# First stage in HGRN's token order with twelve value tiles in it, and the first output's raw weights on SyncE's queue

## The chip, the cores and the metric

One Trainium2 chip, all 8 cores, one program per core on its own data: no exchange between cores. The metric is the device time of the slowest core in microseconds, as a median of runs. Engines: PE is TensorE, DVE VectorE, ACT ScalarE, POOL GpSimd (its queue issues transfers that cast f32 to bf16), SP SyncE (its queue issues transfers that do not).

## The reference, cut to what matters

Two layers over 2560 tokens of width 1024 on each core: 2048 latent tokens (tiles 0 to 15 of 128) and 512 context tokens (tiles 16 to 19).

```
h = rmsnorm(x) * (1 + scale) + shift          # scale, shift, gate = Linear(SiLU(cond))
layer 0: q, z_fwd, z_bwd, v, g | q, k, v, g = h @ w_in_even
         o_a = HGRN2 both directions (4 heads), rmsnorm, * silu(g)
         o_b = neighbourhood / context attention (8 heads), * silu(g)
         x = x + gate * (concat(o_a, o_b) @ w_out_even)
layer 1: conv, bidirectional RG-LRU, * silu(g); x = x + gate * (y @ w_out_odd); final rmsnorm
```

The value rows `v` of HGRN for a token tile are `h[tile] @ w_in_even[:, 1536:2048]`. Context keys and values (`o_k`, `o_v`) are also outputs.

## The kernel before

The plan is seven parts in order: `pre`, `hgrn`, `attn`, `out` 0, `rg`, `out` 1. Every engine has a program written out by hand in which each part is a list of steps; semaphores (`sg[...]`, `up` and `at`) order them. An engine works its own steps strictly in order. After `pre` and after `hgrn` all engines meet (drain and `phase_end`).

**`pre`** (`PRE_STEPS`): four column blocks of layer 0's `w_mod` (`W`, two halves of 1 MB each on SP's queue; VectorE casts one half, ScalarE the other, TensorE multiplies them with SiLU(cond)) and ten pairs of x tiles (`X`, 1 MB each). ScalarE squares and sums each tile (`rms`, L991 and L993), VectorE scales it (`scale_rows`) into one of eight `xn` buffers, TensorE transposes it (`turn_tile`, 8 transposes of 128x128 per tile, L632) into PSUM banks 4 to 7. After four tiles `turned` writes a 512-token group of `hT`: ScalarE chunks 0 to 3 (L1001), VectorE chunks 4 to 7. The order of tiles is 0, 1, ... 19. `turned` starts when the last modulation block is through. Pool waits for `fm(15)`, the end of that block, then issues `load_w(0)` (`hv`, 512 columns of `w_in_e`, 1 MB as bf16) and `load_w(1)` (head 0's four slices of 128 columns).

**`hgrn`**: `HG_PLACE` gives every step of a head a time; `hgrn_steps` sorts them, heads 8500 apart, and each engine takes its own kinds in that order. TensorE: `V(i)` makes the value rows of tile `i` (8 matmuls of 128x512, L672), `Z`, `Q`, `G` are the other projections (`mm8`, L620), `TR` transposes, `KV` chunk states, `ATT`, `O`, `SS`. Their results go through three banks in turn (`HG_BANKS`), and each turn waits until the result three turns back is taken. ScalarE: `VE(i)` copies the values to `vsb` (L1030), `TH`, `LN`, `EX` make the decays. VectorE: `SC` scans (L1320), `K`, `QD`, `KD` (L1473), `CH` (chain of chunk states). All 20 `V` lie in head 0's time. There are two weight slots: `hv` has slot 0, head 0 slot 1, head 1 slot 0 again. So Pool waits for the last `V` and then loads head 1.

**`attn`**: 52 steps, 13 per head pair: `P` (context), then four blocks of `C` (cached keys) and two `R` (local rows R0 to R7). `S` makes scores (L839 for R), `A` adds the bias on VectorE, `E` is Exp on ScalarE, `PV` multiplies with the values; `D` and `Y` end a block and write `yT` (`at_y(m)`). Between them run the projections of the next head pair; in steps 44 to 51 the last are the context rows `N` for `o_k` and `o_v` (L800), which ScalarE copies into one of two `stage` buffers and SP stores; the copy waits for the store two before it. From step 45 on VectorE does one `gated` per step: `woutg[0][k] = raw[k] * gate`, which waits for raw weights `wout` k. Pool's order at the end is:

```
weights(2); weights(3)                 # 3: kv 1, waits for Q(3,3)
wait at_s, at_add of step 38; wait at_y(14)
load_bare(pool, 0)                     # 4 x 512 KB as bf16
wait Q(3,3); load_wout(pool, 0, k) for k in 0..7    # 8 x 512 KB f32 into hT's latent columns
wait N(0,3); load_w(rg 0); wait N(1,3); load_w(rg 1)
```

`Q(3,3)` is the last read of the latent columns. SP's order there: `load_gate(0, 0)`, then the eight stores with `load_gate(0, 1)` and `first_x` among them.

Of the kernel before, what the change touches and what calls it, by code (L numbers as in the profile page):

```python
# [7 lines left out]
AF = mybir.ActivationFunctionType  # L8
# [77 lines left out]
def build_once(book, whole):  # L86
# [102 lines left out]
    def lay(ph):  # L189
# [4 lines left out]
        if kind == "pre":  # L194
            L.raw = [LA.f32(2048).rearrange("p (k n) -> p k n", k=4) for _ in range(4)]
            L.wm = [LA.bf16(8 * 512).rearrange("p (k n) -> p k n", k=8) for _ in range(2)]
            L.silub = LA.bf16(16).rearrange("p (k c) -> p k c", c=2)
            L.xin = [LA.f32(2048).rearrange("p (j n) -> p j n", j=2) for _ in range(3)]
            L.junk = LA.bf16(1024)
            L.xn = [LA.bf16(1024) for _ in range(8)]  # L200
            L.stats = LA.f32(40)
        if kind == "hgrn":
            L.vsb = yT_all[:, 4:8, :].rearrange("p k t -> p (k t)").rearrange("p (i d) -> p i d", d=512)
# [154 lines left out]
    def hgrn_steps():  # L358

        placed = []  # L360
        for what, places in HG_PLACE.items():
            for key, at in places.items():
                if what in ("V", "VE"):
                    placed.append((at, (what, key)))
                    continue
                for h in range(4):
                    if what in ("Z", "TH", "LN", "SC", "EX", "K", "AB", "Q", "QD"):
                        piece = (what, (key[0], h, key[1]), *key[2:])
                    elif what == "I":
                        piece = (what, h)  # L370
                    else:
                        piece = (what, key[0], h, *key[1:])
                    placed.append((at + h * HG_PERIOD, piece))
        return [piece for at, piece in sorted(placed, key=lambda x: x[0])]
# [177 lines left out]
    PRE_STEPS = [("W", 0, 0), ("X", 0), ("W", 0, 1), ("X", 1), ("W", 0, 2), ("X", 2), ("W", 0, 3)]  # L552
    PRE_STEPS += [("X", n) for n in range(3, 10)]
    PRE_W = [x for x in PRE_STEPS if x[0] == "W"]

# [38 lines left out]
    def out_loaded(l, k):  # L594
        return sg[f"wout{k}" if l == 1 else f"wout_early{k}"]

# [18 lines left out]
    def pe_program(pe):  # L615
# [7 lines left out]
        def turn_tile(p, i, L):  # L623
            l = 0 if plan[p] == ("out", 0) else None
            n = i if l is None else out_place(l, i)
            q.wait_ge(*sg["xn"].at((p, i)))
            if n >= 4 and n % 4 == 0:
                before = i // 4 - 1 if l is None else OUT_TILES[l][n - 4] // 4
                q.wait_ge(*sg["hT_act"].at((p, before)))
                q.wait_ge(*sg["hT_dve"].at((p, before)))  # L630
            for k in range(8):
                ins = pe.transpose(out=out_turned(k)[:, 128 * (i % 4):128 * (i % 4 + 1)], in_=L.xn[n % len(L.xn)][:, 128 * k:128 * (k + 1)], identity=ident_b)  # L632
            ins.then_inc(*sg["xnT"].up((p, i)))

        def pre(p, L):
            def W(l, cb):
# [4 lines left out]
                for jj in range(4):  # L641
# [5 lines left out]
                    ins.then_inc(*sg["mod_mm"].up((l, j)))  # L647

            for x in PRE_STEPS:
                if x[0] == "W":  # L650
                    W(*x[1:])
                elif x[1] >= 1:
                    turn_tile(p, 2 * x[1] - 2, L)
                    turn_tile(p, 2 * x[1] - 1, L)
            turn_tile(p, 18, L)
            turn_tile(p, 19, L)

        def hgrn(p, L):
# [9 lines left out]
            def V(i):  # L668
                wait_w(q, ("hv",))
                bk, w = turn("V", i), wslot["hv",]  # L670
                for k in range(8):
                    ins = pe.matmul(bk, lhsT=hT_all[:, k, i * 128:(i + 1) * 128], rhs=w[:, k, :], start=k == 0, stop=k == 7)  # L672
                ins.then_inc(*sg["hg_vmm"].up(i))

# [312 lines left out]
    def act_program(act):  # L987
# [16 lines left out]
        def pre(p, L):  # L1004
            def W(l, cb):
# [5 lines left out]
                act.activation(out=L.wm[cb % 2][:, 4:8, :], in_=L.raw[2 * (n % 2) + 1], func=AF.Copy).then_inc(*sg["wm_act"].up((l, cb)))  # L1011

            for x in PRE_STEPS:
                if x[0] == "W":
# [3 lines left out]
                if jp >= 3 and jp % 2 == 1:  # L1018
                    turned(p, 0, (jp - 3) // 2)
                q.wait_ge(*sg[pre_xsem(jp)].at((p, jp)))  # L1020
                for i in (2 * jp, 2 * jp + 1):
                    rms(p, i, pre_x(L, jp)[:, i % 2, :], L.junk, L.stats[:, 2 * i:2 * i + 1])
            turned(p, 0, 4)

# [280 lines left out]
    def dve_program(dve):  # L1305
# [25 lines left out]
        def scale_rows(p, i, xt, L):  # L1331
# [3 lines left out]
            q.wait_ge(*sg["rstd"].at((p, i)))  # L1335
            if plan[p] == ("out", 0):
                n = out_place(0, i)
                if n >= len(L.xn):
                    q.wait_ge(*sg["xnT"].at((p, OUT_TILES[0][n - len(L.xn)])))
            else:  # L1340
                n = i
                if i >= len(L.xn):
                    q.wait_ge(*sg["xnT"].at((p, i - len(L.xn))))
            ts(L.xn[n % len(L.xn)], xt, rstd, ALU.mult).then_inc(*sg["xn"].up((p, i)))

        def pre(p, L):
# [22 lines left out]
            for x in PRE_STEPS:  # L1369
# [9 lines left out]
                if jp >= 3 and jp % 2 == 1:  # L1379
                    turned(p, 0, (jp - 3) // 2)  # L1380
                if jp >= 1:
                    for i in (2 * jp - 2, 2 * jp - 1):
                        scale_rows(p, i, pre_x(L, jp - 1)[:, i % 2, :], L)
            for i in (18, 19):
                scale_rows(p, i, pre_x(L, 9)[:, i % 2, :], L)
            turned(p, 0, 4)

# [415 lines left out]
    def pool_program(pool):  # L1803
# [9 lines left out]
        def pre(p, L):  # L1813
            q.wait_ge(*sg["fm"].at((0, 15)))
            load_w(0)
            load_w(1)

# [3 lines left out]
        def attn(p, L):  # L1821
# [36 lines left out]
            weights(2)  # L1858
            weights(3)
            q.wait_ge(*sg["at_s"].at((at_step(2, "R", 7), 1)))  # L1860
            q.wait_ge(*sg["at_add"].at((at_step(2, "R", 7), 1)))
            q.wait_ge(*sg["at_y"].at(14))
            load_bare(pool, 0)
            q.wait_ge(*sg["at_x"].at(("Q", 3, 3)))
            for k in range(4):
                load_wout(pool, 0, k)
            for k in range(4, 8):
                load_wout(pool, 0, k)
            q.wait_ge(*sg["at_x"].at(("N", 0, 3)))
# [68 lines left out]
    def sp_program(sp):  # L1938
        q = Once(sp)

        def pre(p, L):
            for x in PRE_STEPS:
                if x[0] == "X":
                    jp = x[1]
                    if 3 <= jp < 6:
                        q.wait_ge(*sg["xn"].at((p, 2 * jp - 5)))
                    if jp >= 6:
                        q.wait_ge(*sg["wm_act" if jp % 2 else "wm_dve"].at((0, 2 + (jp - 6) // 2)))
                    sp.dma_start(out=pre_x(L, jp), in_=xall[256 * jp:256 * (jp + 1), :].rearrange("(j p) n -> p j n", p=128)).then_inc(*sg[pre_xsem(jp)].up((p, jp), 16))
                    continue  # L1950
# [22 lines left out]
        def attn(p, L):  # L1973
# [33 lines left out]
            for slot in range(2):  # L2007
                q.wait_ge(*sg[f"gate_out{slot}"].at(AT_GATES[2 + slot]))
            load_gate(sp, 0, 0, "gate_t0")
            for n in range(8):  # L2010
                which, i = n // 4, n % 4
# [198 lines left out]
```

## Time and profile before

| | us |
|---|---|
| median of 3 runs (lowest, highest) | 1325.45 (1322.82, 1325.57) |
| the profiled execution | 1328.04 |
| its span on core 5, the slowest | 1326.5 |
| spans of the 8 cores | 1290.9 to 1326.5 |
| busy, core 5: PE, DVE, ACT, POOL | 933.9, 897.2, 861.3, 132.9 |

Starts are counted from the first instruction of the core. `pre` ends at 89.5 us, `hgrn` at about 480, `attn` at 802. A row of a timeline merges neighbouring instructions of one line and gives in brackets how long the engine was idle before and what released it. L numbers are lines of the kernel; a helper has one line for all its callers.

### The profile page before, as it was taken

Reading aid. Unit: us, or ns where it says so; the run is one execution under the profiler, and the core shown is the slowest. Engines: PE = TensorE matmul, PEld = TensorE weight load, DVE = VectorE, ACT = ScalarE, POOL = GpSimd, SP = SyncE. Lnnn points to the kernel's source line nnn. Section 1 sums busy time; section 2 is a strip of 40 time slices with the busy share of each in tenths; the row PEclk is TensorE's granted clock in tenths of the full one; section 3 lists DMA queues with packets and bytes.
Section 4 is the critical chain, followed back from the end, with each engine's and each line's share of the span. In section 5 each row is a group of like instructions: output and inputs, shape, how many; then the busy total and the mean of one; then the engine's idle time right before and its main releaser. Section 6 shows DMA issues by size and latency. Waiting matters only on the chain.

```text
span 1326.5 us, 20305 instructions; the slowest of 8 cores (1290.9 to 1326.5 us)
## 1 busy us (share of the span) xinstructions
PE 933.9 (70%) x6481; PEld 448.1 (34%) x6481; DVE 897.2 (68%) x1401; ACT 861.3 (65%) x1254; POOL 132.9 (10%) x138
## 2 busy tenths in 40 slices
PE   0358968577685659888888748997655676554797
PEld 0233433333343324444444314542222232221343
DVE  2446668888788623445454437665898998888986
ACT  4577879698796724464656524456888877889142
POOL 0100000001001060212000200001122101110000
PEclk9999989799787789899999979998778987778788
DMA  9960030303004075869320599681222022014865
GB/s 286 239 123 5 9 33 7 38 1 37 9 6 37 1 119 64 97 94 95 61 34 1 86 216 238 202 252 17 21 20 20 1 20 20 5 32 101 296 223 221
DMA packets 114135, 112.35 MB, mean 85 GB/s; under 512 B 69040, under 2 KB 91760, under 8 KB 113520
## 3 DMA queue, kind: packets, MB, share of 16 engines
q0 software_dynamic: 81584, 34.09, 22.2%
q1 hardware_dynamic: 32448, 76.97, 18.3%
q8 instruction: 55, 0.90, 0.3%
q14 instruction: 48, 0.39, 0.1%
HBM read 116.77 MB, written 24.15 MB: 106 GB/s over the span
## 4 chain that ended last, share of the span: by engine, by line
PE 37%; DVE 23%; issue 15%; ACT 12%; DMA 10%; POOLq 1%; DVEq 1%; POOL 1%; SPq 0%; ACTq 0%
DVE phase L1317 11%; PE psum L908 10%; PE psum L804 8%; PE psum L620 7%; DVE phase L1309 5%; DVE phase L1320 3%; DMA phase<-w_mod 3%; PE psum L672 3%; DMA o_k<-phase 3%; DMA phase<-xall 2%; ACT phase L1102 2%; PE psum L948 2%; ACT phase L1275 1%; DVE persist L1309 1%; ACT phase L1183 1%
## 5 line engine op out<-in xcount | busy, mean ns | idle before, releaser
L620 PE MATMUL psum<-persist 128*128 128x512 bf16 x1280 | 327.8, 410 | 126.2 <-ACT phase L1260 93.6
L1309 DVE TENSOR_TENSOR phase<-psum,phase 128x512 f32<-128x512 f32 (+4 forms) x220 | 149.5, 695 | 131.1 <-ACT phase L1185 60.0
L620 PEld LDWEIGHTS psum<-persist 128*128 128x128 bf16 x1280 | 129.4, 104 | 304.2 <-issue 190.6
L804 PE MATMUL psum<-persist 128*128 128x512 bf16 x640 | 154.6, 391 | 27.6 <-POOLq L1934 10.2
L908 PE MATMUL psum<-phase,persist 128*128 128x512 bf16 x640 | 155.0, 405 | 2.3 <-DVE phase L1309 2.3
L1317 DVE SCALAR_TENSOR_TENSOR phase<-phase,psum 128x128 f32<-128x128 f32 x304 | 105.1, 346 | 38.6 <-PE psum L708 7.7
L991 ACT ACTIVATE phase<-phase 128x1024 bf16<-128x1024 f32 x60 | 63.2, 1054 | 98.1 <-DVE phase L1309 87.8
L1317 DVE SCALAR_TENSOR_TENSOR phase<-psum,persist,phase 128x256 bf16<-128x256 f32 (+4 forms) x131 | 107.2, 862 | 12.3 <-ACT phase L1068 4.0
L1317 DVE SCALAR_TENSOR_TENSOR phase<-phase 128x512 bf16<-128x512 f32 (+3 forms) x84 | 97.0, 1182 | 17.1 <-ACT phase L1252 12.7
L1167 ACT ACTIVATE phase<-phase 128x768 bf16<-128x768 f32 (+1 forms) x64 | 50.1, 789 | 87.4 <-DVE phase L1309 85.1
L1309 DVE TENSOR_TENSOR phase<-phase 128x2560 f32<-128x2560 f32 (+6 forms) x61 | 81.4, 1345 | 28.8 <-ACT phase L1275 26.8
L804 PEld LDWEIGHTS psum<-persist 128*128 128x128 bf16 x640 | 60.2, 100 | 103.8 <-issue 45.9
L1102 ACT ACTIVATE phase<-phase 128x128 bf16<-128x128 f32 x304 | 93.8, 390 | 0.3
L908 PEld LDWEIGHTS psum<-phase,persist 128*128 128x128 bf16 x640 | 65.0, 103 | 84.0 <-issue 38.7
L1248 ACT ACTIVATE phase<-psum,persist 128x1024 f32<-128x1024 f32 x64 | 68.7, 1116 | 22.6 <-PE psum L948 22.5
L1811 POOL DMA_DIRECT2D persist<-w_in_e x35 | 31.3, 908 | 516.8 <-PE psum L620 286.7
L1320 DVE TENSOR_TENSOR_SCAN phase<-phase 128x528 f32<-128x528 f32 (+2 forms) x80 | 68.4, 900 | 16.1 <-ACT phase L1055 16.1
L1320 DVE TENSOR_TENSOR_SCAN phase<-phase,persist 128x2048 f32<-128x2048 f32 x16 | 71.7, 4484 | 1.7
L948 PE MATMUL psum<-phase 128*128 128x512 bf16 x160 | 49.6, 425 | 11.3 <-DVE phase L1317 4.6
L1908 POOL CAST phase<-phase 128x512 bf16<-128x512 f32 (+1 forms) x15 | 32.6, 2175 | 229.8 <-DVE phase L1317 229.8
L632 PE MATMUL psum<-persist,phase 128*128 128x128 bf16 x320 | 31.2, 263 | 26.2 <-DVE phase L1313 14.8
L1170 ACT ACTIVATE phase<-psum 128x1024 bf16<-128x1024 f32 x40 | 38.7, 1021 | 8.7 <-PE psum L819 8.1
(145 smaller groups left out, 1393.0 us busy)
## 6 DMA issues: line engine op xcount, KB each, us to landing
phase<-xall SPq DMA_DIRECT2D x20, 1024.0 KB, 14.2
xres<-phase SPq DMA_DIRECT2D x10, 1024.0 KB, 9.2
phase<-xres SPq DMA_DIRECT2D x10, 1024.0 KB, 11.7
y_all<-phase SPq DMA_DIRECT2D x10, 1024.0 KB, 5.7
phase<-w_mod SPq DMA_DIRECT2D x8, 1024.0 KB, 16.9
persist<-w_in_e POOLq DMA_DIRECT2D x32, 256.0 KB, 10.3
persist<-w_mod POOLq DMA_DIRECT2D x11, 512.0 KB, 9.0
phase<-pm SPq DMA_DIRECT2D x4, 1280.0 KB, 8.8
```

The lines of the kernel that those rows point to most:

```text
L620: ins = pe.matmul(out, lhsT=w[:, k, c0:c0 + n], rhs=rhs_of(k), start=k == 0, stop=k == 7)
L672: ins = pe.matmul(bk, lhsT=hT_all[:, k, i * 128:(i + 1) * 128], rhs=w[:, k, :], start=k == 0, stop=k == 7)
L804: ins = pe.matmul(bk, lhsT=w[:, k, c0:c0 + 128], rhs=hT_all[:, k, t0:t0 + 512], start=k == 0, stop=k == 7)
L908: ins = pe.matmul(out_bank(l, i, half), lhsT=yT_all[:, k, 128 * i:128 * (i + 1)], rhs=L.woutg[c][:, k, 512 * half:512 * (half + 1)], start ...
L948: pe.matmul(bk[:, 512 * h:512 * (h + 1)], lhsT=L.gw[c % 2][:, 2 * d + gt, :], rhs=L.xcb[:, RG_BLOCKS[b]], start=True, stop=True).then_inc( ...
L991: act.activation(out=junk, in_=xt, func=AF.Square, accum_out=ssq).then_inc(*sg["ssq"].up((p, i)))
L1102: act.activation(out=dst, in_=src, func=AF.Identity, scale=L.dec[si][d][:, n:n + 1]).then_inc(*sg["hg_M"].up((si, h, d, j)))
L1167: act.activation(out=L.P[hh][n % 2][:, 0:w], in_=L.sb[hh][:, 0:w], func=AF.Exp).then_inc(*sg["at_p"].up((n, hh)))
L1248: act.activation(out=(a, u)[gt][:, 1024 * h:1024 * (h + 1)], in_=rg_pair(rg_turn("G", c, 5 * d + i)), func=AF.Tanh, scale=0.5, bias=gbh[:, ...
L1309: return dve.tensor_tensor(out=out, in0=in0, in1=in1, op=op)
L1317: return dve.scalar_tensor_tensor(out=out, in0=in0, scalar=s, in1=in1, op0=op0, op1=op1)
L1320: return dve.tensor_tensor_scan(out=out, data0=d0, data1=d1, initial=initial, op0=ALU.mult, op1=ALU.add)
```

## The change

- `pre` takes the tiles in the order `PRE_TILES`: 16 to 19, 12 to 15, 8 to 11, 4 to 7, 0 to 3.
- The first twelve of them get their values in `pre`: after the transposes of pair `jp >= 4` TensorE makes two value tiles into banks 0 and 1, each when the copy of the tile two before is done; ScalarE copies them after its `rms` steps from pair 5 on. `hgrn` keeps tiles 0 to 7 at their places; its turns are counted anew.
- Pool issues `load_w(0)` at once, and `load_w(1)` after ScalarE's `turned` of the second group.
- At the end of attention the bare weights are issued before `kv` 1, and the raw weights go from Pool's queue to SP's, behind the first gate and ahead of the stores.

```
+    PRE_TILES = [16, 17, 18, 19] + [t for g in (3, 2, 1, 0) for t in range(4 * g, 4 * g + 4)]
+    PRE_V = PRE_TILES[0:12]
+    def pre_v_bank(i):
+        return banks[PRE_V.index(i) % 2]
...
@@ hgrn_steps
         for key, at in places.items():
             if what in ("V", "VE"):
-                placed.append((at, (what, key)))
+                if key < 8:
+                    placed.append((at, (what, key)))
...
@@ TensorE; before, the body of V in hgrn
+        def value(i, bk):
+            wait_w(q, ("hv",))
+            w = wslot["hv",]
+            for k in range(8):
+                ins = pe.matmul(bk, lhsT=hT_all[:, k, i * 128:(i + 1) * 128], rhs=w[:, k, :], start=k == 0, stop=k == 7)
+            ins.then_inc(*sg["hg_vmm"].up(i))
...
@@ TensorE, pre
+            def V(n):
+                i = PRE_V[n]
+                q.wait_ge(*sg["hT_act"].at((p, i // 4)))
+                q.wait_ge(*sg["hT_dve"].at((p, i // 4)))
+                if n >= 2:
+                    q.wait_ge(*sg["hg_taken_act"].at(("V", PRE_V[n - 2])))
+                value(i, pre_v_bank(i))
...
+                    turn_tile(p, PRE_TILES[2 * jp - 2], L)
+                    turn_tile(p, PRE_TILES[2 * jp - 1], L)
+                    if jp >= 4:
+                        for n in (2 * jp - 8, 2 * jp - 7):
+                            V(n)
...
@@ ScalarE, pre
+            def VE(n):
+                i = PRE_V[n]
+                q.wait_ge(*sg["hg_vmm"].at(i))
+                act.activation(out=L.vsb[:, i, :], in_=pre_v_bank(i), func=AF.Copy).then_inc(*sg["hg_taken_act"].up(("V", i)))
...
                 if jp >= 3 and jp % 2 == 1:
-                    turned(p, 0, (jp - 3) // 2)
+                    turned(p, 0, PRE_TILES[2 * jp - 6] // 4)
...
+                if jp >= 5:
+                    VE(2 * jp - 10)
+                    VE(2 * jp - 9)
+            VE(10)
+            VE(11)
+            turned(p, 0, 0)
...
@@ Pool, pre
         def pre(p, L):
-            q.wait_ge(*sg["fm"].at((0, 15)))
             load_w(0)
+            q.wait_ge(*sg["hT_act"].at((p, 3)))
             load_w(1)
...
@@ Pool, attn
             weights(2)
-            weights(3)
...
             load_bare(pool, 0)
-            q.wait_ge(*sg["at_x"].at(("Q", 3, 3)))
-            for k in range(4):
-                load_wout(pool, 0, k)
-            for k in range(4, 8):
-                load_wout(pool, 0, k)
+            weights(3)
...
@@ SP, attn
             load_gate(sp, 0, 0, "gate_t0")
+            q.wait_ge(*sg["at_x"].at(("Q", 3, 3)))
+            for k in range(8):
+                load_wout(sp, 0, k)
```

## Rows read from the trace of the kernel before

**Rows 1.** All cores: span and granted clock.

```profile
core 5: 1326.5 us, clock 0.881
```

**Rows 2.** Windows: length, busy us (instructions) per engine, PEclk, DMA share, GB/s.

```profile
48.00:89.50 41.50, 15.46 (x128) 12.69 (x129) 23.79 (x52) 31.18 (x62) 5.09 (x6) 1.00 0.90 181
...
741.00:802.00 61.00, 33.12 (x395) 16.19 (x395) 25.95 (x32) 25.25 (x36) 9.74 (x16) 0.78 0.84 170
...
104.90:164.50 59.60, 59.60 (x315) 27.06 (x316) 38.19 (x97) 46.01 (x78) 0.00 (x0) 0.96 0.03 8
```

**Rows 3.** Chain that ended last: start us, us, what.

```profile
25.91 17.49 DMA phase<-w_mod
...
165.09 2.59 POOL persist L1811 x3
167.69 11.65 DMA persist<-w_in_e
...
751.87 19.21 DMA o_k<-phase
```

**Rows 4.** Windows as in rows 2: transfers of stage one; one load alone.

```profile
678.00:688.00 10.00, 8.62 (x83) 3.75 (x82) 6.05 (x8) 4.80 (x8) 0.00 (x0) 1.00 0.74 107
5.00:45.00 40.00, 6.86 (x128) 6.16 (x128) 11.34 (x34) 20.84 (x30) 0.00 (x0) 1.00 1.00 312
```

**Rows 5.** ScalarE, 48 to 89.5 us, groups: count, busy, mean ns, idle before.

```profile
L991 ACT ACTIVATE phase<-phase 128x1024 bf16<-128x1024 f32 x14 | 14.7, 1048 | 6.4 <-DMA phase<-xall 6.4
L1001 ACT ACTIVATE persist<-psum,persist 128x512 bf16<-128x512 bf16 x20 | 13.9, 774 | 5.0 <-DVE persist L1317 2.6 <-PE psum L632 2.4
```

**Rows 6.** TensorE in time: start, us, line, op, count, idle before.

```profile
73.66 1.87 PE L632 MATMUL psum<-persist,phase 128*128 128x128 bf16 x16 [4.77 <-ACT persist L1001]
...
104.88 3.22 PE L672 MATMUL psum<-persist 128*128 128x512 bf16 x8 [1.93 <-ACT phase L1037]
...
111.74 3.62 PE L672 MATMUL psum<-persist 128*128 128x512 bf16 x16
...
179.47 3.57 PE L620 MATMUL psum<-persist 128*128 128x512 bf16 x8 [6.39 <-DMA persist<-w_in_e]
```

**Rows 7.** Groups, all engines, 104 to 166 us.

```profile
L672 PE MATMUL psum<-persist 128*128 128x512 bf16 x160 | 38.4, 392 | 1.9 <-ACT phase L1037 1.9
...
L1030 ACT ACTIVATE persist<-psum 128x512 bf16<-128x512 f32 x20 | 11.4, 590 | 7.4 <-PE psum L672 7.4
```

**Rows 8.** VectorE in time, HGRN's head.

```profile
115.69 0.42 DVE L1473 COPY phase<-psum 128x512 bf16<-128x512 bf16 x1 [4.96 <-PE psum L696]
...
136.71 2.41 DVE L1320 TENSOR_TENSOR_SCAN phase<-phase 128x528 f32<-128x528 f32 x2 [2.24 <-ACT phase L1055]
```

**Rows 9.** End of attention in time: VectorE, ScalarE, TensorE.

```profile
772.61 1.23 DVE L1309 TENSOR_TENSOR phase<-persist,phase 128x1024 bf16<-128x1024 f32 x1 [19.12 <-DMA persist<-w_out_e]
...
771.22 0.60 ACT L1158 ACTIVATE phase<-psum 128x512 f32<-128x512 f32 x1 [12.53 <-DMA o_k<-phase]
...
784.42 0.60 ACT L1158 ACTIVATE phase<-psum 128x512 f32<-128x512 f32 x1 [4.54 <-DMA o_k<-phase]
...
736.46 0.53 PE L839 MATMUL psum<-phase 64*128 64x64 bf16 x24
...
757.10 0.52 PE L839 MATMUL psum<-phase 64*128 64x64 bf16 x24
...
798.48 0.41 PE L839 MATMUL psum<-phase 64*128 64x64 bf16 x16
```

**Rows 10.** The same time: Pool's issues, SP's queue, VectorE.

```profile
741.56 0.87 POOL L1811 DMA_DIRECT2D persist<-w_in_e  x1 [64.06 <-PE psum L819]
...
745.21 4.27 POOL L604 DMA_DIRECT2D persist<-w_out_e  x8
...
751.87 33.59 SPq L2018 DMA_DIRECT2D o_k<-phase  x4
...
728.14 0.69 DVE L1309 TENSOR_TENSOR persist<-phase 128x512 bf16<-128x512 f32 x1
```

More of the change, by code:

```diff
@@ L201, in lay @@
             L.stats = LA.f32(40)
+            L.vsb = yT_all[:, 4:8, :].rearrange("p k t -> p (k t)").rearrange("p (i d) -> p i d", d=512)
         if kind == "hgrn":
@@ L594, in out_loaded @@
     def out_loaded(l, k):
-        return sg[f"wout{k}" if l == 1 else f"wout_early{k}"]
+        return sg[f"wout{k}"]
     def load_gate(e, l, c, sem):
@@ L623, in turn_tile @@
         def turn_tile(p, i, L):
-            l = 0 if plan[p] == ("out", 0) else None
-            n = i if l is None else out_place(l, i)
+            tiles = PRE_TILES if p == 0 else OUT_TILES[0]
+            n = tiles.index(i)
             q.wait_ge(*sg["xn"].at((p, i)))
             if n >= 4 and n % 4 == 0:
-                before = i // 4 - 1 if l is None else OUT_TILES[l][n - 4] // 4
+                before = tiles[n - 4] // 4
                 q.wait_ge(*sg["hT_act"].at((p, before)))
@@ L652, in pre @@
                 elif x[1] >= 1:
[L653 to L656, printed above, removed]
+                    jp = x[1]
+                    turn_tile(p, PRE_TILES[2 * jp - 2], L)
[3 more added lines that the diff above has]
+                            V(n)
+            turn_tile(p, PRE_TILES[18], L)
+            turn_tile(p, PRE_TILES[19], L)
         def hgrn(p, L):
@@ L668, in V @@
             def V(i):
[L669 to L673, printed above, removed]
+                value(i, turn("V", i))
             def Z(u, d, b):
@@ L1018, in pre @@
                 if jp >= 3 and jp % 2 == 1:
-                    turned(p, 0, (jp - 3) // 2)
+                    turned(p, 0, PRE_TILES[2 * jp - 6] // 4)
                 q.wait_ge(*sg[pre_xsem(jp)].at((p, jp)))
-                for i in (2 * jp, 2 * jp + 1):
+                for i in PRE_TILES[2 * jp:2 * jp + 2]:
                     rms(p, i, pre_x(L, jp)[:, i % 2, :], L.junk, L.stats[:, 2 * i:2 * i + 1])
-            turned(p, 0, 4)
+                if jp >= 5:
[4 more added lines that the diff above has]
+            turned(p, 0, 0)
         def hgrn(p, L):
@@ L1335, in scale_rows @@
             q.wait_ge(*sg["rstd"].at((p, i)))
[L1336 to L1343, printed above, removed]
+            tiles = PRE_TILES if p == 0 else OUT_TILES[0]
+            n = tiles.index(i)
+            if n >= len(L.xn):
+                q.wait_ge(*sg["xnT"].at((p, tiles[n - len(L.xn)])))
             ts(L.xn[n % len(L.xn)], xt, rstd, ALU.mult).then_inc(*sg["xn"].up((p, i)))
@@ L1379, in pre @@
                 if jp >= 3 and jp % 2 == 1:
-                    turned(p, 0, (jp - 3) // 2)
+                    turned(p, 0, PRE_TILES[2 * jp - 6] // 4)
                 if jp >= 1:
-                    for i in (2 * jp - 2, 2 * jp - 1):
+                    for i in PRE_TILES[2 * jp - 2:2 * jp]:
                         scale_rows(p, i, pre_x(L, jp - 1)[:, i % 2, :], L)
-            for i in (18, 19):
+            for i in PRE_TILES[18:20]:
                 scale_rows(p, i, pre_x(L, 9)[:, i % 2, :], L)
-            turned(p, 0, 4)
+            turned(p, 0, 0)
         def hgrn(p, L):
@@ L1945, in pre @@
                     if 3 <= jp < 6:
-                        q.wait_ge(*sg["xn"].at((p, 2 * jp - 5)))
+                        q.wait_ge(*sg["xn"].at((p, PRE_TILES[2 * jp - 5])))
                     if jp >= 6:
                         q.wait_ge(*sg["wm_act" if jp % 2 else "wm_dve"].at((0, 2 + (jp - 6) // 2)))
-                    sp.dma_start(out=pre_x(L, jp), in_=xall[256 * jp:256 * (jp + 1), :].rearrange("(j p) n -> p j n", p=128)).then_inc(*sg[pre_xsem(jp)].up((p, jp), 16))
+                    sp.dma_start(out=pre_x(L, jp), in_=xall[128 * PRE_TILES[2 * jp]:128 * PRE_TILES[2 * jp] + 256, :].rearrange("(j p) n -> p j n", p=128)).then_inc(*sg[pre_xsem(jp)].up((p, jp), 16))
                     continue
```

## The prediction, made before the changed kernel ran

> **What bounds the kernel now.** I read five views. First the spans: the slowest core, 5, takes 1326.5 us [rows 1]; its execution took 1328.0 us, 1.5 us of it around the span and 2.6 us above the median of the runs, 1325.45 us. So I sum changes on core 5's trace and subtract them from 1325.45. What can be told from no change is 0.2%, 2.65 us. Then busy time by stage [rows 2, 4]: no engine bounds the whole. From 5 to 45 us the DMA engines do (share 1.00, ScalarE 20.8 us busy); from 48 to 89.5 ScalarE is busy 31.2 of 41.5 us; from 104.9 to 164.5 TensorE is busy every microsecond, VectorE 38.2, ScalarE 46.0; at the end of attention, 741 to 802, nobody is busy over 33 of 61 us. The chain of waits then names what sets the pace in each [rows 3]: a `w_mod` transfer ends at 43.4 us; the load of HGRN's second weights is issued at 165.1 us, behind the last value tile, and lands at 179.3 us; an `o_k` store holds the chain for 19.2 us from 751.9 us.
>
> **First stage, the transfer.** The early `load_w(0)` moves 1 MB (written) of `hv` on Pool's queue among the `w_mod` and x transfers. From 5 to 45 us the DMA engines are full at share 1.00 [rows 4], so nothing hides it. Its price is read where a load of the same form ran alone, 678 to 688 us: share 0.74 of 10 us, so 7.4 us of the DMA engines; divided by the 1.0 to 1.1 that mixed traffic reaches, I take 7.0. Bounds: 0, if the two queues overlap for free, and 7.4. All comes in front of the last `w_mod` half, so ScalarE's first `turned` at 48.0 us moves to 55.0.
>
> The Trainium skill (DMA: Bandwidth & Descriptors, "Queues, rings and completion order" and "Quick reference") says the queues share the same 16 engines packet by packet and that spreading transfers over issuing engines brings no bandwidth. The full share agrees: by that page the 7 us stand.
>
> **First stage, the engines.** From the first `turned` at 47.98 us to ScalarE's end at 89.25 us are 41.3 us: five `turned` (13.9), 8.8 us idle (6.4 on x transfers, 2.4 on TensorE) and so 18.6 us for seven pairs of `rms`, 2.65 a pair [rows 5]. The late `hv` no longer shares with x 5 and 6, and x 5 is needed at 65.8: the 6.4 us go. Twelve `VE` copies at 0.55 to 0.59 [rows 7] add about 6.8. TensorE gets twelve value tiles: 8 matmuls are 3.2 to 3.6 us at 1.2 GHz (8 at 104.88 and 179.47) and 1.8 at 2.4 GHz (16 in 3.62) [rows 6]. I walked both queues, with 16 transposes at 1.87 us slow [rows 6] and half of it, about 1.0, fast: the first value tile is slow, then TensorE is busy about 9 of each 10.7 us and I let it be at 2.4 GHz. An odd and an even step take ScalarE 10.5 us (`turned` 2.8, four `rms`, four `VE`); TensorE needs 9.3 us and holds it for another 0.3. Early on ScalarE waits 0.6 and 1.5 us for value tiles; at the end tile 11 waits for `VE(8)`'s bank, two tiles of 1.8 us stand in front of the last transposes, and the last `turned` starts 4.1 us after `VE(9)`. Sum 44.1 us instead of 41.3: +2.8. Bounds: -6.4 + 6.8 with nothing waited for, +0.4; and +10 if half the tiles are slow. The added waits: Pool's on `hT_act(3)` (about 66 us) has only `load_w(1)` behind it. That load, in four parts, took 11.7 us to land for head 1 from its last issue [rows 3]; it would be there by 90, and the stage now ends at 99. It costs nothing unless it slips 9 us. The stage ends 9.8 us later.
>
> **HGRN's head.** TensorE loses 12 of the 20 value tiles: 160 matmuls take 38.4 us as a sum of overlapping spans; eight in a row advance the queue by 1.8 us [rows 6], so 21.7 us, and ScalarE loses 6.8 [rows 7]. How much of it reaches the path? Without them TensorE has 37.9 us of work left in those 59.6 us, VectorE 38.2 and ScalarE 39.2 [rows 2]: three equal loads that wait for one another, so at most 20.4 us can go. I walked the three orders from 104.88 us with the rows' times. The freed tensor queue gives VectorE its first `KD` 5.0 us sooner (idle 4.96 on transposes [rows 8]) but VectorE then still waits for ScalarE's Ln and Exp. The scan `SC((0,0,0),1)` starts at 130.4 rather than 136.7 [rows 8], and the last value tile ends at 154.9 rather than 164.5: -9.6. From there `hv`'s slot must be refilled: the same 14.9 us from that tile to head 1's first matmul, which waits 6.4 us on the DMA today [rows 6]. So the whole rest moves by 9.6. Bounds 5 and 20.4; I take the walk. Later heads have none of these tiles.
>
> **End of attention.** VectorE's first `gated` stands behind `wout` 0 and waits 19.1 us, to 772.6 [rows 9]. Today all is on Pool's queue: `kv` 1 at 741.6, then 2 MB of bare weights, then the raw ones at 745.2 [rows 10]. Afterwards bare goes out when block 14 is written, 728.1 plus 0.7 us [rows 10], into idle DMA engines, and is nearly through by 745; `wout` 0 leaves SP's queue at about 742.6 behind half a megabyte of gate, and lands near 750, before the 753.5 at which VectorE asks. That wait goes. What is late next: the `o_k` stores, issued at 751.9 on the same SP queue, now lie behind 4 MB. Gate and `wout` are 4.5 MB of SP's traffic, 14.4 us at the 312 GB/s of the first stage; `kv` 1 is 7.4 us by the lone load of its form [rows 4]; a rest of bare is some 2: 24 us from 742.6, so near 766. The store lands with them, 5 us sooner than today's 771.1. ScalarE wants its buffer at 758.7, so it still waits 8 us (12.5 today), and `E(47)`, due near 762, runs at 767. From R1 at 736.5 to R4 at 757.1 three local steps take 20.6 us [rows 9]; R7, the third after R4, would then be at 777.7 without any stall, where it is at 798.5 today: 20.8 us are lost. I give 5 back to the store and 1.3 to the next stores (4.5 us today, DMA busy; then idle): -14.5. Bounds: -6.2, if only the later waits go, and -20.8. SP's own queue issues eight loads in 5 us and is free before 751.9. What follows, x and out's first tiles, hangs on step 51 as before.
>
> **Sum.** +7.0 +2.8 -9.6 -14.5 = -14.3: 1325.45 - 14.3 = 1311.1, I say 1311. On the profiled execution that is 1313.7.
>
> **The rivals.** (A) TensorE sets the head to its end: all 20.4 us go instead of 9.6; 1300. For it: its 59.6 busy of 59.6 us. Against: the two others are left with as much. (B) The stores behind 4 MB land no earlier than 771, and attention gives 6.2: 1319.4. For it: in-order service of SP's queue; against: the bytes add up to 766. (C), slower: TensorE stays at 1.2 GHz in the first stage, a tile taking 3.4 instead of 1.8 us, nearly all of which ScalarE then waits for: 96 matmuls by 0.21 us, 20.3, less 2 already counted, +18: 1329. It decides from 14.3 / 0.21 = 68 slow matmuls of 96. For it: the stage's transposes now take 1.87 us for 16, and after 6.4 us of idleness the matmuls at 179.5 run at 1.2 GHz; against: at 1.2 GHz it would hardly pause, and in the steady work from 104.9 us on it was at 2.4 GHz by 111.7 [rows 6]. (D) The move to SP brings nothing, since the bytes are the same, and the early bare load only swaps places: 1325.5, same.
>
> On (C), the Trainium skill (TensorE: Matmul & The Clock Gate, Part 1) tells of a kernel that cycles through PSUM banks and pauses between groups so often that the clock keeps switching; two banks and a ScalarE copy between tiles is that pattern. On (D), the page named above on DMA is the rule that speaks for it.
>
> **Chances.** Forecast 0.58; A 0.10; B 0.16; C 0.08; D 0.08. The forecast's own range is 1304 to 1318. The whole: up to B, and with A just outside: 1301 to 1321. Faster by over 0.2%: 0.58 + 0.10 + 0.16 = 0.84; within: 0.08; slower: 0.08.
>
> **What would show it.** First `turned` at 55 (48: the transfer was hidden). Value matmuls before 99 us at 0.216 rather than 0.427 us. ScalarE's end of stage one at 99. Head 1's first L620 matmul at about 179.5 (189 or 169: the head gained nothing or all). VectorE's wait on `w_out_e` gone; the first `o_k` store landing near 766 in old time, and step 51 about 20.8 - 6.3 us nearer to step 47. Wrong would be above all a stage one at 105 or more, or a new wait on `kv` 1 or on the stores as long as the old one.

## The result, and the profile after

The changed kernel takes 1316.6 us (median of 21 runs) where the kernel before takes 1325.45 (median of 21): the ratio is 0.9943, 95% interval 0.9916 to 0.9970. In some executions of either kernel one die runs at a lower clock and is slower, so the ratio and its interval compare only executions without that, while the two medians are of all. By the ratio the change makes the kernel 7.5 us faster, 4.0 to 11.1. I had said 14.3, with 1301 to 1321 as the range. The sign and the range hold; the size is about half of the sum.

The slowest cores of the changed kernel's profiled execution (1310.3 us) are 0 and 7, where it was core 5 in [rows 1]:

```profile
core 0: 1308.6 us, clock 0.880
...
core 5: 1286.8 us, clock 0.890
...
core 7: 1308.1 us, clock 0.883
```

A slowest core says little by itself, so I read the boundaries of the stages as means over the eight cores of each trace. Times in us from a core's first instruction; the last line is what each stretch gained.

| mean of 8 cores | first `turned` | HGRN's first matmul | load for head 1 issued | head 1's first matmul | first `N` matmul | out's first matmul | last matmul |
|---|---|---|---|---|---|---|---|
| before | 48.2 | 88.8 | 163.3 | 176.5 | 741.3 | 790.9 | 1299.9 |
| after | 54.8 | 98.1 | 164.1 | 177.5 | 743.0 | 785.0 | 1291.3 |
| stretch | +6.6 | +2.7 | -8.5 | +0.2 | +0.7 | -7.6 | -2.7 |

(HGRN's first matmul and the two columns behind it are means over all profiled kernels that have the same first stage, four with the old and six with the new, since one execution varies there by 1 us and more.) So the first half of the change paid 9.3 and got back 8.5, and the gain is in the end of attention, where 49.6 us became 42.0, and 2.7 behind it.

The first stage on core 0 in time, ScalarE and TensorE mixed: start, us, line, operation, count, and in brackets the idle time before and what ended it. The lines have new numbers: `turned` is L1023, the value matmuls L646, their copies L1038, `mm8` L627, Pool's `load_w` L1839.

```profile
54.95 2.79 ACT L1023 ACTIVATE persist<-psum,persist 128x512 bf16<-128x512 bf16 x4 [2.59 <-DVE persist L1349]
...
62.48 4.25 PE L646 MATMUL psum<-persist 128*128 128x512 bf16 x16
...
90.90 3.61 PE L646 MATMUL psum<-persist 128*128 128x512 bf16 x16 [1.55 <-ACT persist L1038]
...
94.61 0.60 ACT L1038 ACTIVATE persist<-psum 128x512 bf16<-128x512 f32 x1 [1.13 <-PE psum L646]
...
98.58 10.12 PE L627 MATMUL psum<-persist 128*128 128x512 bf16 x40 [3.17 <-ACTq L1333]
...
179.77 3.57 PE L627 MATMUL psum<-persist 128*128 128x512 bf16 x8 [7.07 <-DMA persist<-w_in_e]
```

The reader should see three things: the first `turned` at 55, not 48; sixteen value matmuls in 3.61 us, so TensorE was at 2.4 GHz in the first stage; and head 1's first matmul at 179.8, where [rows 6] have it at 179.5.

The end of attention on core 0: VectorE, ScalarE, TensorE, then the chain that ended last (start, us, what).

```profile
753.84 1.23 DVE L1341 TENSOR_TENSOR phase<-persist,phase 128x1024 bf16<-128x1024 f32 x1 [4.57 <-DMA persist<-w_out_e]
...
767.15 0.60 ACT L1190 ACTIVATE phase<-psum 128x512 f32<-128x512 f32 x1 [12.68 <-DMA o_k<-phase]
...
770.21 0.60 ACT L1190 ACTIVATE phase<-psum 128x512 f32<-128x512 f32 x1 [0.99 <-DMA o_k<-phase]
...
768.63 1.53 PE L890 MATMUL psum<-phase 128*128 128x64 bf16 x24 [7.64 <-ACT phase L1199]
```

```profile
747.65 19.36 DMA o_k<-phase
```

VectorE's wait of 19.1 us [rows 9] is 4.6 on this core. ScalarE's second wait went from 4.5 to 1.0. But its first is 12.7 us, as it was 12.5, because the store that frees its buffer lands 19.4 us after its issue, as it did 19.2 us after it [rows 3]. TensorE's `PV` (L890) waits 7.6 us for the `E` that is queued behind ScalarE's copy. The prediction had named such a wait as a sign of being wrong, "a new wait on `kv` 1 or on the stores as long as the old one", and this one is as long.

### The profile page after: what moved, and what is told of

Same layout as the page of the kernel before. It is cut to its first block, busy times and chain, and to the rows that moved or that the text cites. A ratio compares the mean times of both kernels' runs of the same rounds, so it can differ in the third digit from the quotient of the medians.

```text
span 1308.6 us, 20307 instructions; the slowest of 8 cores (1286.8 to 1308.6 us)
## 1 busy us (share of the span) xinstructions
PE 932.9 (71%) x6481; PEld 445.9 (34%) x6481; DVE 896.2 (68%) x1401; ACT 861.5 (66%) x1254; POOL 129.1 (10%) x130
## 3 DMA queue, kind: packets, MB, share of 16 engines
q1 hardware_dynamic: 33600, 81.16, 19.1%
## 4 chain that ended last, share of the span: by engine, by line
PE 33%; DVE 24%; issue 17%; ACT 15%; DMA 7%; DVEq 1%; POOLq 1%; ACTq 0%; POOL 0%; SPq 0%
DVE phase L1349 11%; PE psum L930 9%; PE psum L826 9%; DVE phase L1341 7%; PE psum L627 6%; DVE phase L1352 4%; DMA phase<-w_mod 3%; DMA phase<-xall 2%; PE psum L646 2%; DMA o_k<-phase 1%; ACT phase L1307 1%; ACT phase L1134 1%; PE psum L890 1%; ACT phase L1215 1%; PE psum L970 1%
## 5 line engine op out<-in xcount | busy, mean ns | idle before, releaser
L627 PE MATMUL psum<-persist 128*128 128x512 bf16 x1280 | 334.2, 416 | 125.2 <-ACT phase L1292 88.2
L627 PEld LDWEIGHTS psum<-persist 128*128 128x128 bf16 x1280 | 130.6, 105 | 305.9 <-issue 192.7
L826 PE MATMUL psum<-persist 128*128 128x512 bf16 x640 | 152.4, 387 | 27.0 <-POOLq L1957 9.4
L1349 DVE SCALAR_TENSOR_TENSOR phase<-phase 128x512 bf16<-128x512 f32 (+3 forms) x84 | 96.7, 1182 | 17.9 <-ACT phase L1284 13.3
L1352 DVE TENSOR_TENSOR_SCAN phase<-phase 128x528 f32<-128x528 f32 (+2 forms) x80 | 68.4, 900 | 14.3 <-ACT phase L1087 14.3
L1839 POOL DMA_DIRECT2D persist<-w_in_e x35 | 31.5, 914 | 471.2 <-PE psum L627 289.8
L646 PE MATMUL psum<-persist 128*128 128x512 bf16 x160 | 37.1, 383 | 5.6 <-ACT persist L1038 5.0
## 6 DMA issues: line engine op xcount, KB each, us to landing
phase<-xres SPq DMA_DIRECT2D x10, 1024.0 KB, 10.3
phase<-w_mod SPq DMA_DIRECT2D x8, 1024.0 KB, 18.1
```

What stands on the lines that cost most here:

```text
L627: ins = pe.matmul(out, lhsT=w[:, k, c0:c0 + n], rhs=rhs_of(k), start=k == 0, stop=k == 7)
L826: ins = pe.matmul(bk, lhsT=w[:, k, c0:c0 + 128], rhs=hT_all[:, k, t0:t0 + 512], start=k == 0, stop=k == 7)
L1349: return dve.scalar_tensor_tensor(out=out, in0=in0, scalar=s, in1=in1, op0=op0, op1=op1)
L1352: return dve.tensor_tensor_scan(out=out, data0=d0, data1=d1, initial=initial, op0=ALU.mult, op1=ALU.add)
```

## The experiments

Twelve kernels ran. Ratios are to the kernel before, run on the same chip; intervals are 95%.

**1 and 2. The two halves apart.** Experiment 1 keeps the first stage of the change and takes back its loads; experiment 2 is the reverse.

```diff
# 1: the changed kernel with
+            weights(3)
...
             load_bare(pool, 0)
-            weights(3)
+            q.wait_ge(*sg["at_x"].at(("Q", 3, 3)))
+            for k in range(8):
+                load_wout(pool, 0, k)
# and SyncE's eight load_wout left out
```

> Only the first half of the change: tokens in HGRN's order and twelve value tiles in the first stage; the order of loads at the end of attention is that of the kernel before. Theory 1 (the halves are independent, and the boundaries of the two traces can be read one by one): HGRN's head gives back a little less than the first stage takes, attention's first projection starts 1.9 us later, and the kernel is 1 to 3 us slower than before, a ratio of 1.001 to 1.002. Theory 2 (my forecast's terms for this half, +7.0 +2.8 -9.6): no difference, 1.000. Rival (the first half is worth something that the end of attention hides): 4 us or more faster, 0.997 or less.

> Only the second half: the loads at the end of attention moved as in the change, the first stage as before. Theory 1 (independent halves): the end of attention is 7.6 us shorter and the first output stage about 1 us, so 8 to 10 us faster, a ratio of 0.993 to 0.994; ScalarE still waits 12 to 16 us for its first stored buffer, since the store stands behind 4.5 MB on its queue. Theory 2 (my forecast's term): 14.5 us, 0.989. Rival (the halves need one another): under 5 us, 0.997 or more.

Experiment 1: 1.0031 (0.9991 to 1.0071). Experiment 2: 0.9939 (0.9906 to 0.9971). The second half alone is as good as the whole; the first is worth nothing that can be told from no change, and if anything costs. In 2 N to out's first matmul takes 42.7 us as a mean, so the two halves do not need one another.

**3. Fewer bytes ahead of the stores.**

```diff
-            for k in range(8):
+            for k in range(3):
                 load_wout(sp, 0, k)
...
+                if n == 1:
+                    for k in range(3, 8):
+                        load_wout(sp, 0, k)
```

> The changed kernel, but SyncE issues only three of the eight raw weights ahead of the first two key stores, and the other five behind those. Theory 1 (a store waits for what stands ahead of it in its own queue): half a megabyte of gate and 1.5 MB of weights are ahead instead of 4.5 MB in all; the first store lands 8 to 12 us after its issue instead of 19.4, ScalarE's wait of 12.7 us falls to under 5, and the kernel is 5 to 8 us faster than the changed one: 0.988 to 0.991 of the kernel before. Rival (the DMA engines are full and serve all bytes in turn whatever the order): the store lands after 17 us or more and the ratio stays 0.994. Second rival: ScalarE's wait goes, but VectorE waits for the weights that now come later, and the ratio stays 0.994 with the wait in another row.

0.9931 (0.9905 to 0.9957), where theory 1 asked for 0.988 to 0.991. ScalarE on core 3:

```profile
763.53 0.60 ACT L1190 ACTIVATE phase<-psum 128x512 f32<-128x512 f32 x1 [6.33 <-DMA o_k<-phase]
...
778.05 0.60 ACT L1190 ACTIVATE phase<-psum 128x512 f32<-128x512 f32 x1 [10.26 <-DMA o_k<-phase]
```

From the issue of the first store to the copy that it frees are 10.6 us as a mean of eight cores (18.3 in the changed kernel), so a place in the queue does matter. But stores 2 and 3 now stand behind five weights, and ScalarE waits 10.3 us for one of them: 11.5 us of such waits in all, 12.9 before the edit. The wait moved. My second rival had this shape, but put the wait in VectorE's row.

**4. A queue of their own.** ScalarE issues the stores itself, right behind its copies; SyncE's program no longer has them.

```diff
+                q.wait_ge(*sg["at_taken_act"].at(x))
+                act.dma_start(out=(o_k, o_v)[x[1]][x[2] // 2, :, (x[2] % 2) * 128:(x[2] % 2 + 1) * 128, :].rearrange("h t d -> t h d"),
+                              in_=L.stage[n % 2].rearrange("p (h d) -> p h d", d=64)).then_inc(*sg[f"okv{n % 2}"].up((p, n), 16))
```

> The changed kernel, but the eight key and value stores of the last head pair are issued by ScalarE, on its own DMA queue, right behind each copy; the weights stay on SyncE's queue in their order. Theory 1 (order in the queue is what delays them): the first store lands 3 to 8 us after its issue, ScalarE's wait of 12.7 us falls to under 2, less up to 2 us that the eight issues cost ScalarE; 6 to 10 us faster than the changed kernel, 0.986 to 0.990 of the kernel before. Rival (bandwidth): the store lands after 15 us or more, the ratio stays 0.994 or gets worse by ScalarE's issue time.

0.9946 (0.9905 to 0.9987): theory 1 fell. ScalarE on core 6, and what the DMA queues moved from 758 to 768 us, while the first store was under way (q1 is SyncE's queue, q10 ScalarE's, q0 Pool's):

```profile
753.24 0.43 ACTq L1192 DMA_DIRECT2D o_k<-phase  x1
...
772.85 0.60 ACT L1190 ACTIVATE phase<-psum 128x512 f32<-128x512 f32 x1 [12.08 <-DMA o_k<-phase]
```

```profile
## 3 DMA queue, kind: packets, MB, share of 16 engines
q1 hardware_dynamic: 647, 2.37, 68.4%
q0 software_dynamic: 463, 0.46, 32.2%
q10 hardware_dynamic: 641, 0.16, 7.6%
```

With nothing ahead of it in its queue (q10) the store still takes 17.9 us as a mean. It is 256 KB in 1,024 pieces of 256 bytes (the profile calls a piece a packet), 64 for each of 16 engines; a raw weight comes in rows of 4 KB. In these ten microseconds ScalarE's queue moved 641 pieces and SyncE's 647: one for one, whatever their size; Pool's queue moved 463. So a store of small pieces advances one piece for each large piece of the other queue, and it ends about when the weights do: on core 6 the last weight landed at 771.7 us and the store at 772.7.

Rows of the kernel before say the same: on core 5 the store took 19.2 us [rows 3] although only the gate, half a megabyte, had gone ahead of it on SyncE's queue and had landed. What filled the engines was Pool's queue (q0), from 751.87 to 771.1 us:

```profile
q0 software_dynamic: 1780, 3.23, 98.2%
q1 hardware_dynamic: 1151, 0.29, 10.7%
```

The Trainium skill (DMA: Bandwidth & Descriptors, "Queues, rings and completion order") has each engine go round the queues and change between them only at the end of a packet, which it says holds several descriptors. The counts here don't tell single pieces from packets of as many pieces on either queue, since both give one for one; turns that went by bytes would give sixteen small pieces for one of 4 KB, and those the counts exclude.

**5. The same with smaller pieces.** This one tests that reading: the raw weights come in two halves of 512 columns, 2 KB pieces.

```diff
+        for c in ((slice(0, 512), slice(512, 1024)) if l == 0 else (slice(0, 1024),)):
+            e.dma_start(out=lays[plan.index(("out", l))].raw[k][:, c], in_=src[k * 128:(k + 1) * 128, c]).then_inc(*out_loaded(l, k).up((l, k), 16))
```

> The kernel with the key stores on ScalarE's queue, but each raw weight of the first output is loaded in two halves of 512 columns, so that SyncE's queue holds the same 4 MB in twice as many packets of half the size. Theory 1 (the DMA engines take the queues in turn, one packet of each: a store has 64 packets of 256 bytes for each engine, and in the kernel with whole rows each of them waited for one packet of 4 KB, until the 64 of those were through): each now waits for a packet of 2 KB, and the first store lands 9 to 14 us after its issue instead of 19.5; ScalarE's wait falls from 12 us to 2 to 7. Rival (a store is finished only with all that is under way, or its own packets are slow): it lands after 17 us or more again. The time: 0.990 to 0.994 of the kernel before by theory 1, unless the weights come later for it; 0.9946 by the rival.

The first store took 14.5 us as a mean of eight cores, 13.4 to 15.9, against 17.9 (16.1 to 19.8) in experiment 4: shorter on each core, by less than the 9 to 14 us that I expected. On core 6 from 758 to 766 us:

```profile
q1 hardware_dynamic: 1036, 1.88, 74.3%
q0 software_dynamic: 211, 0.20, 16.5%
q10 hardware_dynamic: 1032, 0.26, 14.6%
```

It is one for one again, now at 130 pieces a microsecond on each of the two queues instead of 65. The turns are shown; why the landing came only 3.4 us sooner is not. ScalarE's waits add up to 10.8 us (10.5 in experiment 4), as the second store took over. The runs are too few for a ratio with an interval, and N to out's first matmul is 42.0 us (42.9 in experiment 4, 42.0 in the changed kernel).

**6. The bare weights early, and nothing else.** The kernel before, with one line of Pool's program moved.

```diff
-            weights(3)
...
             load_bare(pool, 0)
+            weights(3)
```

> The kernel before, but GpSimd issues the second output's plain weights as soon as their room is free, ahead of the key and value weights; the raw weights stay on its queue behind both, and the first stage is as before. Theory 1 (what the second half gains is DMA time that was idle, and it comes with this one swap): VectorE's wait for the first raw weights falls from 19 us to 4 to 8, and 6 to 8 us are gained: 0.994 to 0.995 of the kernel before. Rival 1 (the move of the raw weights to SyncE's queue is what gains): under 3 us, 0.998 or more. Rival 2 (the raw weights on GpSimd's queue leave SyncE's to the key stores, which then land in half the time): more than 9 us, under 0.993.

0.9915 (0.9887 to 0.9944), N to out's first matmul 41.4 us. The rows on core 2, and then a window of the kernel before, core 5 (form as in [rows 2]):

```profile
763.40 1.22 DVE L1309 TENSOR_TENSOR phase<-persist,phase 128x1024 bf16<-128x1024 f32 x1 [4.25 <-DMA persist<-w_out_e]
...
775.59 0.60 ACT L1158 ACTIVATE phase<-psum 128x512 f32<-128x512 f32 x1 [11.25 <-DMA o_k<-phase]
```

```profile
726.00:741.00 15.00, 13.83 (x124) 6.53 (x124) 9.96 (x16) 7.75 (x12) 0.00 (x0) 1.00 0.00 1
```

VectorE's wait is down to 5.3 us as a mean (16.7 before, 1.6 in the changed kernel), the first store still frees its buffer 17.5 us after its issue (19.0 before), and the time is no worse than with the raw weights on SyncE's queue. So that move brings nothing that can be told, and the early bare load has the gain: it uses 15 us in which the DMA engines had stood idle (share 0.00). The ratio is below the 0.994 to 0.995 that I expected and is the number of rival 2, under 0.993; but what rival 2 rests on, stores that land in half the time, did not happen. Why the ratio is lower than that of experiment 2 isn't shown; the two intervals overlap.

**7 and 8. Buffers instead of an earlier landing.** Five buffers for the copies on their way out: the two of before, one behind them, and the room of `woutg[0]` for k = 6 and 7, which VectorE then writes only when those stores are through. Experiment 7 does it to the changed kernel, 8 to experiment 2.

```diff
+            L.late = [LA.f32(512), LA.t[:, 7680:8192], LA.t[:, 7168:7680]]
...
-                    if n >= 2:
-                        q.wait_ge(*sg[f"okv{n % 2}"].at((p, n - 2)))
+                    if n >= 5:
+                        q.wait_ge(*sg[f"okv{n % 5}"].at((p, n - 5)))
...
+            if l == 0 and k >= 6:
+                q.wait_ge(*sg[f"okv{10 - k}"].at((p - 1, 10 - k)))
```

> The changed kernel with five buffers instead of two for the new keys and values on their way out, so ScalarE's third copy waits for no store. Loads, stores and their order are the same. Theory 1 (ScalarE's wait for the first store is what is left of my -14.5 for the end of attention): the waits of 12.7 and 1.0 us go, the last step of attention comes 6 to 11 us sooner, and the kernel runs at 0.986 to 0.990 of the kernel before. Rival 1 (the engines of the DMA are the bound, and what waits next, the raw weights 3 to 7, the bare gate row or the first tokens of the output stage, comes no sooner): gain under 3 us, ratio 0.992 to 0.994, with VectorE or TensorE waiting for a load in ScalarE's place.

> The kernel before with the second half of the change and five buffers for the new keys and values; the first stage as before. Theory 1 (the first half of the change is worth nothing or costs 1 to 4 us): as the changed kernel with five buffers or 1 to 4 us faster than it, 0.984 to 0.989 of the kernel before. Rival (the first half gains): slower than it by 2 us or more.

7: 0.9862 (0.9815 to 0.9909). 8: 0.9835 (0.978 to 0.989). ScalarE in 7, core 4, the third to fifth copy, and what TensorE waits for next:

```profile
761.62 0.58 ACT L1191 ACTIVATE phase<-psum 128x512 f32<-128x512 f32 x1
...
767.92 0.58 ACT L1191 ACTIVATE phase<-psum 128x512 f32<-128x512 f32 x1
...
771.33 0.60 ACT L1191 ACTIVATE phase<-psum 128x512 f32<-128x512 f32 x1 [0.46 <-PE psum L823]
...
769.35 1.89 PE L823 MATMUL psum<-persist 128*128 128x512 bf16 x8 [0.68 <-DMA persist<-w_in_e]
```

No copy waits for a store any more, and N to out's first matmul is 33.2 us instead of 42.0. The stores land no sooner than before (18.1 us after issue, 18.2 in the changed kernel, means): it is the wait for the buffer that cost 8.8 us. 33.2 is also 16.4 less than before: my -14.5 was there to be had, but not by this change. Next in line is `kv` 1, which in the combined kernel of experiment 9 holds TensorE 2.9 us on core 6 and 1.0 us as a mean.

**9. The value weights later, and both repairs together.** Pool's first issue waits for the last half of `w_mod`.

```diff
+            q.wait_ge(*sg["wraw3"].at((p, 3)))
             load_w(0)
```

> The changed kernel, but GpSimd issues HGRN's value weights only when the last half of w_mod has landed, near 43 us, instead of at the start. Theory 1 (the 1 MB costs the transfer-bound stretch its 7 us and is hidden anywhere behind it): ScalarE's first turned step goes back from 55 to 48 us, the weights are there before the first value tile asks near 56, and the first stage ends 5 to 7 us sooner; 0.989 to 0.991 of the kernel before. Rival 1 (the weights then share with token pairs 5 and 6, and ScalarE waits for those again, 6.4 us in the kernel before): the first stage ends 1 us sooner or less, ratio 0.994. Rival 2: the first stage ends 6 us sooner but HGRN's head waits for something else, its second weights above all, and gives it back.

> The changed kernel with both repairs: GpSimd issues the value weights when the last half of w_mod has landed, and the new keys and values have five buffers. Theory 1 (the two are independent): 0.9886 + 0.9862 - 0.9943 = 0.9805 of the kernel before, 25 to 26 us faster. Rival (they draw on the same slack): 0.985.

Later weights alone: 0.9886 (0.985 to 0.9923), and HGRN's first matmul at 92.4 us instead of 98.1. On core 7:

```profile
44.40 1.02 POOL L1839 DMA_DIRECT2D persist<-w_in_e  x1 [43.70 <-DMA phase<-w_mod]
...
48.37 2.79 ACT L1023 ACTIVATE persist<-psum,persist 128x512 bf16<-128x512 bf16 x4 [2.60 <-DVE persist L1349]
...
60.00 1.06 ACT L1013 ACTIVATE phase<-phase 128x1024 bf16<-128x1024 f32 x1 [0.83 <-DMA phase<-xall]
...
57.02 6.35 PE L646 MATMUL psum<-persist 128*128 128x512 bf16 x16 [0.92 <-DMA persist<-w_in_e]
```

The first `turned` is back at 48 and the weights are hidden but for 0.9 us. Head 1's first matmul comes at 170.5 us as a mean; in the combined kernel, which has the same first stage, at 174.6; against 177.5, the late load is worth 3 to 7 us, 5 as the mean of both. Combined: 0.9839 (0.9813 to 0.9866). I expected 0.9805; the interval leaves it out and holds the rival's 0.985. What the repaired first half is worth stays open. Beside experiment 2, which lacks the first half, the late load gives 0.9886 against 0.9939, and that difference just clears the two intervals taken together; with five buffers in both, 0.9839 against 0.9835 (experiment 8), nothing is left of it.

**10. Eight and sixteen value tiles.** Experiment 10a is the changed kernel with eight; 10b is the combined one of 9 with sixteen, the last four behind the last transposes.

```diff
-    PRE_V = PRE_TILES[0:12]
+    PRE_V = PRE_TILES[0:8]    # 10b: [0:16]
```

> The changed kernel with eight value tiles instead of twelve in the first stage; the other four go back to their places in HGRN's order. Theory 1 (HGRN's head is bound in part by TensorE, and each tile costs it more than it costs the first stage): the first stage ends 2 to 3 us sooner, the head takes 3 to 5 us more, and the kernel is 0 to 3 us slower than the changed one: 0.994 to 0.997 of the kernel before. Rival (the head is bound by VectorE and ScalarE, and the tiles were free there): 2 to 3 us faster than the changed one, 0.992.

> The same with sixteen value tiles in the first stage, the last four behind its last transposes. Theory 1 (a tile that leaves HGRN's head saves about 2 us there, as the step from eight to twelve did): the first stage ends 4 to 6 us later, the head is 6 to 8 us shorter, 1 to 3 us faster than with twelve: 0.978 to 0.980 of the kernel before. Rival 1 (with twelve gone TensorE is no longer what the head waits for): the first stage's 4 to 6 us are lost, 0.984 to 0.985.

10a: 0.9985 (0.9952 to 1.0019), by the number slower than the changed kernel, but the two intervals overlap; HGRN starts 3.2 us sooner (94.9), and head 1's first matmul is at 179.4, 1.9 us later. 10b: 0.9834 (0.9808 to 0.9861), the same as with twelve and not the 0.978 to 0.980 that I expected; head 1's first matmul at 173.1, 1.5 us sooner than in its twin. So the last four of the twelve tiles save the head 5.1 us for 3.2 in the first stage. Whether sixteen gain anything the scatter of one execution hides.

## Why the prediction was right in sign and half in size

- **The `hv` transfer, +7.0.** Right: +6.6, and experiment 9 takes it away by moving that one load. The full share of the DMA engines [rows 4] was the right row to read.
- **The engines of the first stage, +2.8.** Measured +2.7 as a mean. The walk held in detail on core 0: the last copies wait 1.64 and 1.13 us, the last `turned` starts at 95.5, and the granted clock was 0.98 of 2.4 GHz from 62 to 99 us, so rival C did not come.
- **HGRN's head, -9.6.** Measured -8.5. TensorE was busy 43.2 of 54.2 us there afterwards, so rival A (TensorE to the end, -20.4) did not come either: with a third of its work gone the three engines wait for one another, as the three equal loads of [rows 2] let expect.

```profile
110.50:164.70 54.20, 43.23 (x238) 19.42 (x239) 40.47 (x103) 43.00 (x70) 0.00 (x0) 0.87 0.03 8
```

- **The end of attention, -14.5.** This is the term that failed: -7.6, near my lower bound of -6.2, and 6.9 us off where the whole sum is off by 6.8. Two steps of it were mis-sized.

  The first is the choice of the core. I took what core 5 loses, 20.8 us, since from R1 to R7 it takes 62.0 us [rows 9] and would take 41.2 without a stall. That 41.2 is right: it is the mean of the eight cores in experiment 7, where no copy waits for a store. But the eight cores of the kernel before take 54.6 to 62.0 us, 57.6 as a mean, so a core loses 16.4 us and core 5 is the extreme. The changed kernel takes 50.1. So 4.4 of the 6.9 us are this step.

  The second is the wait that I left standing: 6.3 us in the sum, 8.9 as measured (50.1 less 41.2). The step in it: "24 us from 742.6, so near 766", which let the store land 5 us sooner. It took 19.4 us from its issue, as before, and ScalarE's 12.5 us became 12.7, not 8. From the issue of `wout` 0 to the landing of the first store are 28.8 us on core 0 (738.2 to 767.0) and 27.2 as a mean, and the engines were full all that time:

```profile
738.20:767.10 28.90, 17.11 (x196) 7.68 (x192) 13.33 (x16) 10.91 (x16) 1.75 (x2) 0.82 1.08 239
...
q1 hardware_dynamic: 3229, 5.21, 60.1%
q0 software_dynamic: 2526, 1.66, 47.3%
```

  The terms that I had in the sum were nearly right. By the DMA pieces of each size in the eight traces, gate and weights took 14.4 us of the engines (14.4 in the sum), `kv` 1 8.2 (7.4) and the rest of the bare weights 1.2 (2). What I had put at nothing was in the same window: the stores' own pieces, 2.4 us, and the first weights of the next stage (`load_w(rg 0)`, issued 21.7 us after `wout` 0 as a mean), 2.1 us.
- **Rivals B and D.** B put the first store where it landed, and its 6.2 us for the term is near the 7.6. But its cause, the order of SyncE's queue, is only half of it: order matters (experiment 3), yet a queue of its own gives nothing (4), and nor does a SyncE queue without the weights (6). Full engines that take the queues' pieces in turn do it (4 and 5). D, the move to SyncE's queue bringing nothing, is true of that edit alone (6); the rule that the prediction cites for it (the Trainium skill, DMA: Bandwidth & Descriptors; it stands there under "Rules for kernel authors") agrees with that. The gain is the early bare load, which D also called an even swap, wrongly.
- **What follows** the end of attention gave 2.7 us, which I had at zero, and I made no experiment for it. It was luck for the total: up to out's first matmul the traces differ by 5.9 us, at the last matmul by 8.6.

## What to carry to other kernels

A store of small rows is not served by its bytes: it gets about one piece for each piece of a full queue beside it, so beside large rows it lasts about as long as they do, even on a queue of its own. Before a load is moved in front of a store or beside it, list everything that will be under way until the store lands, the next stage's loads and the stores themselves too. Where a buffer is freed by such a store, more buffers were worth more than any order of queues tried here: 8.8 us, for three buffers of 256 KB in room that nothing needed yet. Size a saving on all cores of a trace: the slowest core may be slowest just because it lost most there. And split a change with two halves: one moved line had the whole gain, and a load that was moved too far forward cost the first stage 6.6 us.

## What the runs showed of the hardware

A store of 256 KB in rows of 256 bytes takes 2.6 to 2.8 us with little beside it (the first three `o_v` stores of the changed kernel, core 0) and 17.9 us on its own queue beside two full ones. Two queues that SyncE and ScalarE issue on were served one piece for one, 647 to 641 with pieces of 4 KB against 256 bytes and 1,036 to 1,032 with 2 KB; halving the large pieces made the store 14.5 us.

Loads that cast from f32 to bf16 cost the engines what their f32 side costs. Bare weights arrive as 2 KB pieces out of 4 KB rows and fill the engines at 164 GB/s as written (changed kernel, core 0, 727 to 737 us):

```profile
DMA packets 834, 1.64 MB, mean 164 GB/s; under 512 B 42, under 2 KB 42, under 8 KB 833
## 3 DMA queue, kind: packets, MB, share of 16 engines
q0 software_dynamic: 833, 1.62, 96.3%
```

`w_mod` and the tokens, which are not cast, reached 312 GB/s at the same share [rows 4]. A bare piece of 2 KB written held its engine for 0.19 us as a mean, a plain piece of 4 KB 0.21 and a plain `w_mod` piece of 2 KB 0.11. So the smaller number of GB/s is not a matter of small pieces or of Pool's queue: in the kernel before the raw weights go through Pool's queue uncast, and their 4 KB pieces took 0.21 us too.

Two profiled executions with the same first stage and head (the two kernels of experiment 9) differ by 4.0 us at head 1's first matmul, as a mean of eight cores, so a boundary of one trace carries that much.
